# FFN first product with tokens stationary in every group, up and gate turned by VectorE and carried by transfers, second product two groups behind

### Which function is being tuned?

```python
def conv_ffn(x, w_in, conv_w, conv_b, w_out):
    up, gate = jnp.split(x @ w_in, 2, axis=-1)
    up = lax.conv_general_dilated(
        up, conv_w[:, None, :], window_strides=(1,),
        padding=[(CONV_WIDTH - 1, 0)],
        dimension_numbers=("NWC", "WIO", "NWC"),
        feature_group_count=up.shape[-1]) + conv_b
    return (jax.nn.gelu(up) * gate) @ w_out
...
    x = layer_norm(DEEPNORM_ALPHA * x + f, ln_g[layer, 1], ln_b[layer, 1])
```

### Which lines change?

All 11 groups now hold the tokens stationary: for each half of the tokens, 512 columns (256 of up, 256 of gate) go by, with a weight chunk of four rows of tiles by both kinds. The sum of two halves and the turning by TensorE are gone. VectorE turns each bank of 128x512 in blocks of 32x32 into `turned`, SP issues four transfers of 128 KB that carry the blocks to their partitions, and ScalarE copies up beside its first tap. The second product stands two groups behind, and the hidden values have four buffers in place of two. The places of splits among the other steps change with it.

```diff
+            return base + (3 * i + 6 if i < GROUPS - 2 else 2 * GROUPS + i)
+        return base + (2 * i if i < 3 else 3 * i - 2) + which
+    def second_behind(i):
+        return [i - 2] if i >= 2 else []
...
+        up = headT[1][:, 0:2, :]
+        in_moved = headT[1][:, 4:8, :]
...
-        up_bank, gate_bank = side[0:2], side[2:4]
+        in_banks = [side[0:2], side[2:4]]
...
+        def carried(part):
+            return in_moved.rearrange("p a (j s t) -> p j s a t", j=4, s=ST)[:, part]
+        def by_quarters(tile):
+            return tile.rearrange("p (s a t) -> p s a t", s=ST, a=4)
...
+            def in_move(layer, i):
+                t = GROUPS * layer + i
+                sp.wait_ge(in_turned, ST * t + ST)
+                for a in range(4):
+                    sp.dma_start(in_moved[:, a, :], turned[32 * a:32 * a + 32, t % 2, :, :]).then_inc(in_carried, 16)
+            def load(c, *parts):
+                if c in ffn_moves_ahead:
+                    in_move(*ffn_moves_ahead[c])
...
+                    split_hi(ffn_chunk(layer, i, 0) + RING)
+                    if i < GROUPS - 1:
+                        split_hi(ffn_chunk(layer, i, 1) + RING)
+                    else:
+                        split_hi(ffn_chunk(layer, i, 1) + RING, 0)
+                        split_hi(ffn_chunk(layer, i, 1) + RING, 1)
                     for tt in range(2):
+                        if tt == 0:
+                            act.wait_ge(in_carried, 64 * (t + 1))
+                        if t > 0:
+                            act.wait_ge(conv_done, 2 * t + tt - 1)
+                        nc.scalar.activation(by_quarters(up[:, tt, :]), carried(tt), ACT.Copy)
+                        nc.scalar.activation(by_quarters(conv[:, tt, :]), carried(tt), ACT.Identity,
+                                             scale=conv_cols[:, layer, 2 * FT + 2 * i + tt:2 * FT + 2 * i + tt + 1],
+                                             bias=conv_cols[:, layer, 3 * FT + 2 * i + tt:3 * FT + 2 * i + tt + 1]
                                              ).then_inc(tap_done, 1)
+                    for n in second_behind(i):
+                        if i < GROUPS - 1:
+                            split_hi(ffn_chunk(layer, n, 2) + RING)
                     for tt in range(2):
                         act.wait_ge(conv_done, 2 * t + tt + 1)
                         if t > 0:
                             act.wait_ge(hidden_done, 2 * t + tt - 1)
                         nc.scalar.activation(gelu[:, tt, :], conv[:, tt, :], ACT.Gelu_apprx_tanh).then_inc(gelu_done, 1)
                     for tt in range(2):
                         act.wait_ge(hidden_done, 2 * t + tt + 1)
+                        if tt == 0 and i >= HIDDEN:
+                            act.wait_ge(chunk_used, ffn_chunk(layer, i - HIDDEN, 2) + 1)
+                        nc.scalar.activation(hT_hi[i % HIDDEN][:, tt, :], hidden[:, tt, :], ACT.Copy).then_inc(hhi_done, 1)
+                    if i == GROUPS - 1:
+                        split_hi(ffn_chunk(layer, i - 2, 2) + RING, 0)
+                        split_hi(ffn_chunk(layer, i - 2, 2) + RING, 1)
+                for i in range(GROUPS):
+                    ffn_group(i)
...
-                    def add_parts(tt, total, bank, ready, done):
-
-                        dve.wait_ge(*ready[tt])
-                        nc.vector.tensor_reduce(total[:, tt, :], bank[tt][:, :].rearrange("p (a q) -> p q a", a=2),
-                                                AX.X, ALU.add).then_inc(done, 1)
-
...
+                def turn_in(i, st):
                     t = GROUPS * layer + i
+                    dve.wait_ge(*((in_rows_done, t + 1) if st == 0 else (chunk_used, ffn_chunk(layer, i, 1) + 1)))
+                    if st == 0 and t >= 2:
+                        dve.wait_ge(in_carried, 64 * (t - 1))
+                    bank = (wide[0:2] if i == 0 else in_banks[(i - 1) % 2])[st]
+                    into = turned[:, t % 2, :, :].rearrange("p b (j s t) -> p b j s t", j=4, s=ST)
+                    nc.vector.transpose(into[:, :, :, st, :], bank[:, :].rearrange("p (j f b) -> p b j f", j=4, b=4)
+                                        ).then_inc(in_turned, 1)
+                def make_hidden(i, tt):
+                    t = GROUPS * layer + i
+                    dve.wait_ge(gelu_done, 2 * t + tt + 1)
+                    if t > 0:
+                        dve.wait_ge(hhi_done, 2 * t + tt - 1)
+                    nc.vector.tensor_tensor(by_quarters(hidden[:, tt, :]), by_quarters(gelu[:, tt, :]), carried(2 + tt),
+                                            ALU.mult).then_inc(hidden_done, 1)
+                def make_h_lo(i, tt):
+                    dve.wait_ge(hhi_done, 2 * (GROUPS * layer + i) + tt + 1)
+                    nc.vector.tensor_tensor(hT_lo[i % HIDDEN][:, tt, :], hidden[:, tt, :],
+                                            hT_hi[i % HIDDEN][:, tt, :].bitcast(F32), ALU.subtract).then_inc(hlo_done, 1)
+                def ffn_group(i):
+                    t = GROUPS * layer + i
+                    last = i == GROUPS - 1
+                    split_lo(ffn_chunk(layer, i, 0) + RING)
+                    turn_in(i, 0)
+                    turn_in(i, 1)
+                    if last:
+                        split_lo(ffn_chunk(layer, i, 1) + RING, 0)
+                        split_lo(ffn_chunk(layer, i, 1) + RING, 1)
+                    else:
+                        split_lo(ffn_chunk(layer, i, 1) + RING)
                     for tt in range(2):
                         dve.wait_ge(tap_done, 2 * t + tt + 1)
+                        link(nc.vector.scalar_tensor_tensor(conv[:, tt, 1:SEQ], up[:, tt, 0:SEQ - 1],
+                                                            conv_cols[:, layer, FT + 2 * i + tt:FT + 2 * i + tt + 1],
                                                             conv[:, tt, 1:SEQ], ALU.mult, ALU.add))
+                        nc.vector.scalar_tensor_tensor(conv[:, tt, 2:SEQ], up[:, tt, 0:SEQ - 2],
+                                                       conv_cols[:, layer, 2 * i + tt:2 * i + tt + 1],
                                                        conv[:, tt, 2:SEQ], ALU.mult, ALU.add).then_inc(conv_done, 1)
+                    if last:
                         for tt in range(2):
+                            make_hidden(i, tt)
+                            make_h_lo(i, tt)
+                        if ffn_chunk(layer, i - 2, 2) + RING == SHARED:
                             split_shared_lo()
                         return
+                    for n in second_behind(i):
+                        split_lo(ffn_chunk(layer, n, 2) + RING)
                     for tt in range(2):
+                        make_hidden(i, tt)
                     for tt in range(2):
+                        make_h_lo(i, tt)
+                ffn_group(0)
...
+                def in_product(i):
+                    t = GROUPS * layer + i
+                    chunks = [ffn_chunk(layer, i, h) for h in range(2)]
+                    banks = wide[0:2] if i == 0 else in_banks[(i - 1) % 2]
+                    if i >= 3:
+                        pe.wait_ge(in_turned, ST * (t - 2) + ST)
+                    for h, st in ((0, 0), (1, 0), (0, 1), (1, 1)) if i == 0 else ((0, 0), (0, 1), (1, 0), (1, 1)):
+                        c = chunks[h]
+                        for k in range(4):
+                            kt = 4 * h + k
+                            if st == 0 and k % 2 == 0 and (c, k // 2) in POOL_PARTS:
+                                pe.wait_ge(pool_lo_done, pool_count(c, k // 2))
+                            elif st == 0 and k == 0:
+                                pe.wait_ge(lo_done, c + 1)
+                            if i == 0 and st == 0 and kt in (6, 7):
+                                x_transposes(2 * layer + 1, (kt - 4,))
+                            if i == 0 and k == 0:
+                                pe.wait_ge(xlo_done, 8 * layer + 4 + 2 * st + h + 1)
                             rs = slice(st * P, (st + 1) * P)
+                            cols = slice(k * HALF, (k + 1) * HALF)
+                            last = product(banks[st][:, :], xT_hi[:, kt, rs], xT_lo[:, kt, rs],
                                            w_hi[c % RING][:, cols], w_lo[c % RING][:, cols], kt == 0, kt == KT - 1)
                         if st == 1:
                             last.then_inc(chunk_used, 1)
...
-                def with_hi(bank, slot, tt):
-                    for kt in range(KT):
-                        nc.tensor.matmul(by_two(bank), w_hi[slot][:, tile_cols(kt, tt)], xT[:, :, kt, :], start=kt == 0,
-                                         stop=False, skip_group_check=True)
-                def with_lo(bank, slot, tt):
-                    for kt in range(KT):
-                        last = nc.tensor.matmul(by_two(bank)[:, 1, :], w_lo[slot][:, tile_cols(kt, tt)], xT_hi[:, kt, :],
```

(211 more changed lines are left out.)

38 lines of the change are left out of this document (4 added, 34 removed).

### What does the profiler show before the change?

One profiled execution on the slowest core, in us unless ns is written; L12 is line 12 of the kernel. 1 busy time (PEld: TensorE's weight loads), 2 busy tenths in 40 slices (PEclk: granted clock), 3 DMA queues, 4 the chain that ended last, 5 costly groups with the idle time before them and its releaser, 6 DMA issues.

```text
span 598.3 us, 8585 instructions
## 1 busy us (share of the span) xinstructions
PE 589.4 (99%) x3216; PEld 501.1 (84%) x3216; DVE 464.9 (78%) x841; ACT 323.7 (54%) x520; POOL 50.5 (8%) x84
## 2 busy tenths in 40 slices
PE   8999999999999999999999999999999999999995
PEld 6887777898888888889888888889888888888894
DVE  4989994877777778777979797688677777777776
ACT  5756684265445444456445678935554555545430
POOL 6300000300000000000120003132000000000003
PEclk9999999999999999999999999999999999999998
DMA  8996865363556686554457955343755555755601
GB/s 306 296 341 215 261 186 189 139 223 109 184 191 209 211 280 211 192 169 173 172 203 222 302 177 186 108 140 101 251 191 182 188 170 204 242 172 201 210 2 70
DMA packets 82293, 116.38 MB, mean 195 GB/s; under 512 B 11292, under 2 KB 60236, under 8 KB 82252
## 3 DMA queue, kind: packets, MB, share of 16 engines
q1 hardware_dynamic: 80812, 111.64, 56.3%
q0 software_dynamic: 1152, 4.19, 2.1%
q10 hardware_dynamic: 288, 0.00, 0.0%
HBM read 108.23 MB, written 1.05 MB: 183 GB/s over the span
## 4 chain that ended last, share of the span: by engine, by line
PE 98%; DVE 1%; ACT 0%; DVEq 0%; issue 0%
PE wide L1294 18%; PE wide L1295 18%; PE wide L1296 18%; PE score L1501 11%; PE score L1507 6%; PE turn L1501 5%; PE outb L1501 5%; PE outb L1507 3%; PE turn L1507 3%; PE score L1307 1%; PE turn L1393 1%; PE outb L1419 1%; PE score L1296 1%; PE score L1295 1%; PE score L1294 1%; PE wide L1315 1%
## 5 line engine op out<-in xcount | busy, mean ns | idle before, releaser
L965 DVE TENSOR_TENSOR w_lo<-raw,w_hi 128x2048 fp32r<-128x2048 f32 (+1 forms) x120 | 211.0, 1776 | 60.6 <-ACT w_hi L772 60.4
L772 ACT ACTIVATE w_hi<-raw 128x2048 fp32r<-128x2048 f32 (+1 forms) x126 | 182.2, 1483 | 34.5 <-PE wide L1296 23.6
L1294 PE MATMUL wide<-w_hi,xT 128*128 128x512 f32 (+1 forms) x256 | 95.7, 374 | 0.3 <-DVE w_lo L1031 0.2
L1294 PE MATMUL wide<-w_hi,oT_hi 128*128 128x512 f32 x240 | 95.3, 397 | 0.0
L1295 PE MATMUL wide<-w_lo,oT_hi 128*128 128x512 f32 x240 | 93.7, 391 | 0.0
L1296 PE MATMUL wide<-w_hi,oT_lo 128*128 128x512 f32 x240 | 93.6, 390 | 0.0
L1296 PE MATMUL wide<-w_hi,xT 128*128 128x512 f32 (+1 forms) x256 | 93.0, 363 | 0.0
L1295 PE MATMUL wide<-w_lo,xT 128*128 128x512 f32 (+1 forms) x256 | 92.9, 363 | 0.0
L893 ACT ACTIVATE qT<-kT,conv_cols 128x256 f32<-128x256 f32 x36 | 21.7, 602 | 93.1 <-DVE kT L1198 93.1
L1501 PE MATMUL score<-xT,w_hi 128*128 128x512 f32 x288 | 68.3, 389 | 0.0
L1501 PEld LDWEIGHTS score<-xT,w_hi 128*128 128x128 f32 x288 | 53.9, 188 | 11.1
(11 more groups left out here) (182 smaller groups left out, 809.6 us busy)
## 6 DMA issues: line engine op xcount, KB each, us to landing
raw<-in_ffn_w_in SPq DMA_DIRECT2D x44, 1024.0 KB, 5.1
raw<-in_ffn_w_out SPq DMA_DIRECT2D x22, 1024.0 KB, 4.9
raw<-in_a_w_qkv SPq DMA_DIRECT2D x9, 1024.0 KB, 6.1
raw<-in_w_kv_shared SPq DMA_DIRECT2D x8, 1024.0 KB, 5.6
raw<-in_a_w_o SPq DMA_DIRECT2D x4, 1024.0 KB, 6.5
raw<-in_b_w_q SPq DMA_DIRECT2D x4, 1024.0 KB, 5.1
raw<-in_b_w_o SPq DMA_DIRECT2D x4, 1024.0 KB, 5.1
raw<-in_a_w_qkv SPq DMA_DIRECT2D x4, 512.0 KB, 7.7
```

Source lines behind the costliest of these rows:

```text
L772: ins = nc.scalar.activation(w_hi[c % RING][:, part], raw[c % RAW_RING][:, part], ACT.Copy)
L965: ins = nc.vector.tensor_tensor(w_lo[c % RING][:, part], raw[c % RAW_RING][:, part], w_hi[c % RING][:, part].bitcast(F32), ALU.subtract)
L1294: nc.tensor.matmul(dst, a_hi, b_hi, start=start, stop=False, skip_group_check=True)
```

### How long did it take before?

| what | before |
|---|---|
| median of 3 runs | 600.15 us (599.94 to 600.39) |
| span of the profiled execution | 598.3 us |
| PE busy | 589.4 us (99%) |
| DVE busy | 464.9 us (78%) |
| ACT busy | 323.7 us (54%) |
| chain that ended last | PE 98%, DVE 1% |
| convolution's first tap on ACT (L893), 128x256 | 602 ns |
| GELU (L903) and hi part of the hidden values (L914) on ACT, 128x256 | 411 and 418 ns |
| further taps on DVE (L1207, L1210) | 484 and 483 ns |
| sum of the two halves on DVE (L1198), four in each group | 686 ns |

### Faster or slower?

Run time went up by 11.4%.

The changed kernel takes 668.8 us (667.1 to 670.1) against 600.05 us before, a ratio of 1.114 (95% interval 1.1125 to 1.1161). The span of the profiled execution is 664.8 us, 66.5 longer.

What follows compares the result with a forecast made beforehand. A loop over ScalarE, VectorE and transfers, 18.5 us against TensorE's 16.4, was to bound the FFN: about 209 us per layer against 183.5 before, about 25 more each, 50 in all, 650. Predicted 647 us, range 622 to 672.

Steps and rivals of the forecast that it cites:

- the new products: First product of the FFN: 48 products of 512 columns per group, 10.92 us, saving about 7 us over both layers.
- Its group of products: TensorE's products of one FFN group after the change, forecast at 16.4 us against 16.55 before.
- The loop: FFN, hi copies of one group to the next over ScalarE, VectorE and transfers: 18.5 us, setting the pace from group 2.
- Splits, turns and taps: Steps inside each pass: hi splits 1.9 us, lo splits 2.3 each, two turns 1.3, up copies and taps about 1.9.
- The issues and landing of the transfers: Four transfers of turned blocks in each pass: 2.2 us of issues plus 3.1 of landing.
- First hidden values: Start of each FFN layer: ready 23 us after the first product begins.
- The tail: End of each FFN layer: 15 us to the last lo part, then 8 us of second products left.
- The total of 647 us: Whole kernel's forecast time, range 622 to 672 us; slower by over 0.2% given 0.92.
- group 1: Second group of each FFN layer, forecast about 15 us after the first hidden values.
- the eight passes: Middle of each FFN layer: eight loops of 18.5 us to group 9.
- The forecast's way to end not slower: FFN loop steps overlap to under 16.4 us; tail wait about 3 us per layer, about 598 us; faster given 0.06.
- The rivals: Added work and traffic cost time anywhere, TensorE slower with new products, or VectorE's work sets the pace; no chances given.

### Why the forecast of slower held, and what its sum left out

The main cause: in the changed kernel TensorE no longer sets the pace of the FFN. A group's hi split, lo split, turns, transfers, taps, third split, GELU and hidden values follow one another in the program order of ScalarE and VectorE, and the next group's hi split comes only behind them. One pass takes 18.4 us (eight passes in 147.4), and TensorE's group 16.3. With the turns ahead of the first lo split and the transfers one weight load earlier, and no instruction added or removed, the kernel took 602.1 us in place of 668.8.

Point by point:

- The forecast had the new products save about 7 us. Held: with the transfers left out the kernel took 592.6 us, 7.5 less than before. So TensorE is not slower with tokens stationary; the saving was there and was buried. Its group of products takes 16.3 us, 16.4 forecast.
- The loop was forecast at 18.5 us (its terms add up to 18.6). Held as a sum (18.4), but not in every part. Splits, turns and taps had their listed durations. The issues and landing of the transfers were taken from the mixer at 5.3 us together; from the end of the turns to ScalarE's first copy of the carried values it was 6.1 us on the mean of groups 2 to 10, and small overlaps elsewhere made up for it.
- Why the transfers were longer: SP issued them just behind a weight load of 1 MB that the first lo split of the group had set free, on the same queue. The forecast had no term for that. With the transfers issued ahead of that load, and nothing else moved, their median landing fell from 4.0 to 2.8 us and the kernel took 640.9 us. The Trainium skill, "DMA: Bandwidth & Descriptors", section "Queues, rings and completion order", says that each DMA engine takes the descriptors of one queue in ring order; the trace agrees, with 4.0 us behind the load and 2.8 ahead of it.
- First hidden values were forecast 23 us after the layer's first product. Missed: 29 us (142.5 less 113.4). 8.3 us passed there from the turns' end to the first copy, 3 more than the sum had. The same chain also holds an activation-table load of 1.3 us ahead of the first GELU, and the turns began 1.7 us after the group's last product, behind three lo splits on VectorE; how much of these two the 23 us had allowed for stays open.
- The tail was forecast at 15 us to the last lo part and 8 us of second products behind it. The first was 16; the second was 11.8 us, since TensorE had waited 13.0 us and 14 products then started about 0.43 us apart in place of 0.2275 before, at a granted clock of 0.52. The prediction had no term for the clock.
- The total of 647 us was 22 us short, so 668.8 lies near the upper end of the stated range (622 to 672). In the first layer the chain was 220 us long, not 209: 6 in group 0, 1 in group 1, less 1 in the eight passes, 1 in the last pass and 4 in the tail.
- The forecast's way to end not slower, steps of the loop overlapping until it took under 16.4 us, did not come about by itself: the pass stayed at 18.4 us. With the turns ahead of the first lo split it did: passes of 16.3 us, one wait of about 3 us at the end of each layer as supposed there (5.7 us in two), and 602.1 us where 598 was supposed.

Seen from TensorE, the measured time adds up: 592.6 us with the transfers left out, 52.8 us of waits for lo parts and last hidden values, and 21.9 us by which the same products are longer busy, 667.3 us, against 668.8 measured. This divides the time up; the cause is the loop. With one more VectorE instruction in each group, placed where VectorE waits for the transfer, the products were 6.6 us less busy (595.4) and the same waits 8.0 us longer (60.8), at nearly the same time.

The rivals fall. That the added work and traffic, or slower products on TensorE, cost the time wherever they stand is ruled out by the 602.1 us with the same instructions in another order. That VectorE has too much to do is ruled out too: an extra VectorE instruction of 1.75 us in each group, where VectorE waits for the transfer, left the time at 671.0 us. Inside the loop, between lo split and turns, it cost 10 us at first (679.1), because the weight load hid it; with the transfers ahead of the load it cost 33.1 us (640.9 to 674.0). It had been expected to cost 38 us inside the loop; that was wrong for that reason, and why even the 33.1 fall 5 us short stays open.

Where the saving goes when the loop is short enough: with the turns first the kernel still took 602.1 us, 9.5 above the kernel without transfers. 5.7 us of it are waits at the ends of the layers, where the last group's turns, transfer and convolution stand behind the last first product with too little second product left to cover them, and PE is 3.6 us longer busy (583.7 against 580.1). So even with its loop mended the change is 0.25% slower than before (0.13 to 0.37%).

### What carries over to other kernels?

When a step that one engine did alone becomes a round trip over several engines and a transfer, add up the loop from one iteration to the next in the program order of each engine, not the busy shares: here VectorE fell from 78% to 68% busy, and the kernel lost 11%. A distance of two groups hides a delay once; it doesn't hide a loop that is longer than the pace. Look first at whether a long split can stand behind the step that starts the round trip, and issue short transfers ahead of the bulk load that shares their queue.

### What was not expected of the hardware?

- A transfer of 128 KB behind a 1 MB load on the same queue landed at a median of 4.0 us, ahead of it at 2.8; over 22 groups that place was worth 27.9 us.
- In the middle of a layer, waits of 1.3 to 3.4 us were followed by stretches at the lower level of TensorE's clock (1.2 of 2.4 GHz) in some places and not in others. After one of 3.04 us (at 248.96 us) products started 0.43 us apart for 3 us, at a granted clock of 0.54; after one of 1.86 us (at 193.44) they did so soon after; after one of 3.38 us (at 162.06) they started 0.23 us apart at once, at a granted clock of 1.00. So the length of the wait alone did not decide it.
- The products of the changed kernel were 21.9 us longer busy in all than with the transfers left out, though TensorE did not set the pace in the middle of the layers.
